# Expert layer of a hybrid block: the gate moved to the hidden rows, the copy of y moved to ScalarE, and the last tile's down product and scatter cut in two column halves

### What does this kernel compute?

```python
gates = g_gate * e_w
expert_id = g_idx * EXPERTS_PER_GROUP + e_idx
dense_gates = jnp.einsum('tk,tke->te', gates, jax.nn.one_hot(expert_id, N_EXPERTS, dtype=f32))
y = jnp.zeros_like(xf)
for e in range(N_EXPERTS):
    hid = jax.nn.silu(xt @ w_g[e]) * (xt @ w_u[e])
    y = y + dense_gates[:, e:e + 1] * (hid @ w_d[e]).astype(f32)
```

### Which lines change?

The gate of a row now multiplies the hidden rows: the instruction that multiplied the up product by the silu (`hid`) takes the gate column as a third factor. ScalarE copies y out of PSUM unchanged into `ysb` at the end of each pass of the loop, where VectorE multiplied it before. Of the last tile, TensorE makes the columns 0 to 511 of the down product first and then the columns 512 to 1023; ScalarE copies each half when it is complete, and GpSimd adds each half to the output with an indirect DMA of its own. A wait of VectorE ahead of the loop (`pad_stored`) is left out.

```diff
--- before.py
+++ after.py
@@ -353,6 +353,9 @@
         ht_evac = sem("ht_evac")
         gcol_ready = sem("gcol_ready")
         y_ready = sem("y_ready")
+        last_y = sem("last_y")
+        last_index = sem("last_index")
+        last_ready = sem("last_ready")
 
         NI = NM * NB
         slope = [2.0 ** (-8.0 * (hh + 1) / NM) for hh in range(NM)]
@@ -630,8 +633,17 @@
                 next_rows(g + 2)
                 add_rows(g)
             add_rows(nt1)
-            add_rows(nt1 + 1)
-            pool.wait_ge(scattered, nt1 * 16 + 32)
+
+            pool.wait_ge(scattered, nt1 * 16 + 16)
+            nc.gpsimd.tensor_copy(idx_s[:, 0:1], ltok[:, bass.ds(nt1, 1)]).then_inc(last_index, 1)
+            pool.wait_ge(last_index, 1)
+            for s in range(2):
+                pool.wait_ge(last_ready, s + 1)
+                nc.gpsimd.indirect_dma_start(
+                    out=out, out_offset=bass.IndirectOffsetOnAxis(ap=idx_s[:, 0:1], axis=0),
+                    in_=ysb[:, s * HALF:(s + 1) * HALF], in_offset=None, compute_op=ALU.add,
+                    element_offset=s * HALF).then_inc(scattered, 16)
+            pool.wait_ge(scattered, nt1 * 16 + 48)
             pool.wait_ge(gathered, nt1 * 16 + 32)
 
 
@@ -875,6 +887,11 @@
                 act.wait_ge(ht_done, g)
                 A(hTh[:, :, :].rearrange("p k n -> p (k n)"), ps[:, 6, :], ACT.Copy).then_inc(ht_evac, 1)
 
+            def y_out(g):
+                act.wait_ge(part_used[2], g * NC)
+                act.wait_ge(scattered, g * 16)
+                A(ysb[:], y_ps, ACT.Copy).then_inc(y_ready, 1)
+
             x_evac(1)
             silu(0)
             x_evac(2)
@@ -901,7 +918,12 @@
                 with act.If(first != 0):
                     for c in range(NC):
                         high(2, c, e, g * NC + (c + 1 - NC))
+                y_out(g)
             h_evac(nt)
+            act.wait_ge(scattered, nt * 16)
+            for s in range(2):
+                act.wait_ge(last_y, s + 1)
+                A(ysb[:, s * HALF:(s + 1) * HALF], ps[:, 4 + s, :], ACT.Copy).then_inc(last_ready, 1)
 
 
         @block.vector
@@ -1265,24 +1287,18 @@
                                 hTh[:, :, :].rearrange("p k n -> p (k n)").bitcast(F32), ALU.subtract).then_inc(hT_lo, 1)
 
             def hidden(g):
+
+                V.tensor_copy(gcol[:, 0:1], lgate[:, bass.ds(g, 1)] if not isinstance(g, int) else lgate[:, g:g + 1]).then_inc(gcol_ready, 1)
+                dve.wait_ge(gcol_ready, g + 1)
                 dve.wait_ge(sil_ready, g + 1)
                 dve.wait_ge(part_used[1], g * NC + NC)
-                V.tensor_tensor(hid[:], ps[:, 1, :], sil[:], ALU.mult).then_inc(hid_ready, 1)
-
-            def gated(g):
-
-                V.tensor_copy(gcol[:, 0:1], lgate[:, bass.ds(g - 1, 1)]).then_inc(gcol_ready, 1)
-                dve.wait_ge(gcol_ready, g)
-                dve.wait_ge(part_used[2], g * NC)
-                dve.wait_ge(scattered, g * 16)
-                V.tensor_scalar(ysb[:], y_ps, gcol[:, 0:1], None, ALU.mult).then_inc(y_ready, 1)
+                V.scalar_tensor_tensor(out=hid[:], in0=ps[:, 1, :], scalar=gcol[:, 0:1], in1=sil[:], op0=ALU.mult,
+                                       op1=ALU.mult).then_inc(hid_ready, 1)
 
             x_low(1)
             for j in range(3):
                 for c in range(2 if j == 0 else 0, NC):
                     low(j, c, c + 1)
-                if j == 0:
-                    dve.wait_ge(pad_stored, 16)
             hidden(0)
             x_low(2)
             nt = dve.value_load(tiles_i[0:1, 0:1], min_val=NE, max_val=MAX_TILES)
@@ -1307,10 +1323,7 @@
                 with dve.If(first != 0):
                     for c in range(NC):
                         low(2, c, e * NC + (c + 1))
-                gated(g)
-                dve.wait_ge(y_ready, g)
             h_low(nt)
-            gated(nt)
 
 
         @block.tensor
@@ -1610,7 +1623,13 @@
             pe.wait_ge(hid_ready, nt)
             hidden_transposed()
             pe.wait_ge(hT_lo, nt)
-            product(2, (4, 5), (hTh, hTl), NE * NC - NC + 1)
+            pe.wait_ge(lo_ready[2], NE * NC)
+            for s in range(2):
+                for n in range(KE):
+                    for a, w in ((0, whi), (0, wlo), (1, whi)):
+                        last = mm_(ps[:, 4 + s, :], (hTh, hTl)[a][:, n, :], w[2 * NC + n][:, s, :],
+                                   start=(n == 0 and a == 0 and w is whi), stop=(n == KE - 1 and a == 1))
+                last.then_inc(last_y, 1)
 
 
 _NAMES = ['x', 'norm1_g', 'w_in', 'conv_w', 'conv_b', 'w_gate_a', 'b_gate_a', 'w_gate_x', 'b_gate_x',
```

### Where does the old version spend its time?

How to read it: one execution, slowest core, us unless ns; L and a number is a source line. 1 busy time by engine, 2 the same in 40 slices (tenths; PEclk the granted TensorE clock), 3 DMA queues, 4 the chain that set the end, 5 groups by cost and what they waited for, 6 DMA issues and landing times.

```text
span 1001.5 us, 13326 instructions
## 1 busy us (share of the span) xinstructions
PE 924.9 (92%) x4399; PEld 754.1 (75%) x4400; DVE 655.8 (65%) x879; ACT 507.0 (51%) x741; POOL 123.3 (12%) x163
## 2 busy tenths in 40 slices
PE   4999999999999987999956999999999999999983
PEld 3877767776878876888845788888888888888872
DVE  6655547877839998333247586868776767777650
ACT  7365556343248887232233455646464646566620
POOL 1000000111200110100000011212121212121211
PEclk8999999999999998999975999999999999999996
DMA  8111111448639800443263696979889796969722
GB/s 255 56 43 43 42 43 49 141 143 215 155 105 249 168 2 1 169 148 126 105 231 107 207 325 203 369 237 336 290 285 344 241 364 211 379 196 377 222 42 42
DMA packets 91429, 181.86 MB, mean 182 GB/s; under 512 B 12886, under 2 KB 33411, under 8 KB 91395
## 3 DMA queue, kind: packets, MB, share of 16 engines
q1 hardware_dynamic: 81634, 146.80, 43.5%
q0 software_dynamic: 9760, 34.61, 13.5%
HBM read 150.98 MB, written 30.41 MB: 181 GB/s over the span
## 4 chain that ended last, share of the span: by engine, by line
PE 82%; DVE 6%; ACT 6%; issue 3%; DMA 1%; SPq 0%; POOL 0%; DVEq 0%; ACTq 0%; POOLq 0%
PE ps L1581 40%; PE ps L1336 16%; PE ps L1435 9%; PE ps L1419 4%; PE ps L1565 2%; ACT pr L805 2%; PE ps L1508 1%; DVE pr L1079 1%; PE ps L1469 1%; PE ps L1372 1%; PE ps L1452 1%; PE ps L1588 1%; PE ps L1483 1%; DMA xs_a<-in_x 1%; ACT wT L771 1%
## 5 line engine op out<-in xcount | busy, mean ns | idle before, releaser
L1124 DVE TENSOR_TENSOR wlo<-raw,whi 128x1024 fp32r<-128x1024 f32 x192 | 225.0, 1220 | 48.8 <-ACT whi L851 26.0
L851 ACT ACTIVATE whi<-raw 128x1024 fp32r<-128x1024 f32 x192 | 197.7, 1058 | 75.6 <-PE ps L1581 74.4
L1581 PE MATMUL ps<-whi,xTh 128*128 128x512 f32 x384 | 153.9, 401 | 4.8 <-DVE xTl L1259 4.8
L1581 PE MATMUL ps<-whi,xTl 128*128 128x512 f32 x384 | 152.1, 396 | 0.0
L1581 PE MATMUL ps<-wlo,xTh 128*128 128x512 f32 x384 | 151.1, 393 | 0.0
L1336 PE MATMUL ps<-hnTh,wih 128*128 128x512 f32 x256 | 109.1, 426 | 0.0
L1336 PE MATMUL ps<-hnTl,wih 128*128 128x512 f32 x256 | 101.9, 398 | 0.0
L1336 PE MATMUL ps<-hnTh,wil 128*128 128x512 f32 x256 | 101.7, 397 | 0.0
L1581 PEld LDWEIGHTS ps<-whi,xTh 128*128 128x128 f32 x384 | 72.8, 189 | 20.4 <-DVE xTl L1259 2.8
L1581 PEld LDWEIGHTS ps<-whi,xTl 128*128 128x128 f32 x384 | 72.7, 189 | 16.4
L1581 PEld LDWEIGHTS ps<-wlo,xTh 128*128 128x128 f32 x384 | 72.8, 190 | 15.8
(11 more groups left out here) (279 smaller groups left out, 1600.4 us busy)
## 6 DMA issues: line engine op xcount, KB each, us to landing
raw<-in_w_expert_gate SPq DMA_DIRECT2D x64, 512.0 KB, 6.6
raw<-in_w_expert_up SPq DMA_DIRECT2D x64, 512.0 KB, 5.9
raw<-in_w_expert_down SPq DMA_DIRECT2D x64, 512.0 KB, 8.2
wraw<-in_w_in SPq DMA_DIRECT2D x20, 512.0 KB, 4.6
qk_rows<-st_hi POOLq DMA_DIRECT2D x16, 256.0 KB, 2.4
qk_rows<-st_lo POOLq DMA_DIRECT2D x16, 256.0 KB, 3.2
qs<-qk_rows SPq DMA_DIRECT2D x8, 512.0 KB, 10.0
kh<-qk_rows SPq DMA_DIRECT2D x8, 512.0 KB, 11.9
```

Of the source, the lines that this page charges most:

```text
L851: A(whi[NC * j + c][:].rearrange("p k n -> p (k n)"), raw[:, j, c, :], ACT.Copy).then_inc(hi_ready[j], 1)
L1124: V.tensor_tensor(wlo[NC * j + c][:].rearrange("p k n -> p (k n)"), raw[:, j, c, :], whi[NC * j + c][:].rearrange("p k n -> p (k n)").bitc ...
L1581: last = mm_(ps[:, bank, :], lhs[a][:, n, :], rhs, start=(n == 0 and a == 0 and w is whi), stop=(n == (KD, KD, KE)[j] - 1 and a == 1))
```

### How long did it take before?

| | before |
|---|---|
| time, median of 3 | 1002.72 us (1001.27 to 1003.47) |
| profiled execution: time, span | 1003.28 us, 1001.5 us |
| TensorE busy | 924.9 us (92%) |
| VectorE busy | 655.8 us (65%) |
| ScalarE busy | 507.0 us (51%) |
| GpSimd busy | 123.3 us (12%) |
| mean granted TensorE clock | 0.964 |

### Faster or slower?

The edit hardly moved the run time (-0.34%).

| | before | after |
|---|---|---|
| time, median | 1003.10 us (1000.94 to 1003.82, 8 runs) | 1000.57 us (997.32 to 1000.98, 8 runs) |
| profiled execution: time, span | 1003.28 us, 1001.5 us | 1000.61 us, 998.8 us |
| VectorE busy | 655.8 us | 627.6 us |
| ScalarE busy | 507.0 us | 528.5 us |
| mean granted TensorE clock | 0.964 | 0.967 |

The ratio of after to before is 0.9966, with a 95% interval of 0.9955 to 0.9976: 3.4 us faster, between 2.4 and 4.5. The medians alone differ by 2.5 us, near the lower end.

What follows compares the result with a forecast made beforehand. The prediction took TensorE to bound the loop and the serial tail to hold the gain: 1.3 + 0.5 + 0.7 + 0.4 + 1.0 = 3.9 us, giving 998.8 us, between 997.0 and 1000.8.

Steps and rivals of the forecast that it cites:

- nothing from the loop: Loop: TensorE is the bound at 100.00 of 100 us; VectorE's and ScalarE's changed work fits in idle time, no gain.
- first two terms: Tail at TensorE: 1.3 us from the last down product starting earlier and 0.5 us from a shorter half-speed stretch.
- the others: Tail behind TensorE: 0.7 us from a half copy, 0.4 us at GpSimd, 1.0 us from the smaller last scatter.
- 1.3 us from the earlier start of the last product: Tail: hTl waits for ScalarE instead of VectorE's y, so the last down product starts near 976.4 instead of 977.77.
- 0.5 us from a shorter half-speed stretch: Last product: shorter TensorE wait saves 0 to 2.6 us; 0.5 counted, as the first half waits for the previous scatter.
- 0.7 us from a half copy: Behind TensorE in the tail: a whole y of 1.28 us becomes a half copy of 0.58, gaining 0.7 us.
- 0.4 us at GpSimd: Last scatter's start: half of GpSimd's 0.8 us wait after y may go, as the index is already there.
- the clock term: Last product: 0.5 us counted for a shorter half-speed stretch, limited by the first half waiting for the previous scatter.
- 1.0 us from half the bytes: Last scatter: it carries half the bytes, so 1 us comes off its 6.1 us to landing.
- the rival: Each pass's turn: y copy delays weight highs, TensorE waits 0.3 us in 23 passes, 6.9 us; slower kernel given 0.04.

### Why was the prediction right?

The forecast was 3.9 us from the tail and nothing from the loop, 998.8 us. The change gained 3.4 us (ratio 0.9966, interval 0.9955 to 0.9976) and came out at 1000.57 us, near the upper end of the forecast range (1000.8). The main cause is the order of work on VectorE. The last low part hTl, for which TensorE waits, stood behind VectorE's 1.28 us y of the tile before. With y on ScalarE, hTl starts 0.16 us after the last weight part instead of 1.69, and TensorE's wait falls from 4.42 to 2.89 us. The scatter of the tile before, on which the last copy into `ysb` has to wait, also starts 1.8 us sooner (3.05 instead of 4.88 us into the tail), as the y that it carries is ready sooner. With the gate on the hidden rows and y on ScalarE, but the last product, copy and scatter left whole, the tail, from the start of the last hidden transposes to the end, fell from 28.75 to 26.11 us, and the kernel took 1001.55 us (ratio 0.9983, interval 0.9974 to 0.9993). With the whole change the tail was 25.40 us. With the last product and scatter in column halves, but y still on VectorE, the time did not change measurably (ratio 0.9995, interval 0.9980 to 1.0011).

The sum of the forecast came close in part by luck: its first two terms came out 0.60 us too small together, and the others 1.15 us too large.

- **Nothing from the loop: right.** TensorE was busy for 100.00 of 100 us in both kernels, while VectorE gave up 28.2 us of busy time in all and ScalarE took on 21.5. From TensorE's restart at the entry of the loop to the last transposes, profiles without a drop of the clock took 411.34 us before and 411.05 or 411.34 with y on ScalarE.
- **1.3 us from the earlier start of the last product: 1.53 measured.** The y copy on ScalarE took 1.00 us, not the 1.16 taken from two half copies. hTh and the last weight part then ended within 0.13 us of each other (976.11 and 975.98), so this order had little more to give.
- **0.5 us from a shorter half-speed stretch: 0.87 between the profiles.** The clock stood at 0.50 for about 6.8 us before, 1.55 us of them inside TensorE's wait, and for 3.4 us after. With TensorE's wait at 4.4 us the last product took 8.24 and 8.68 us in two profiles of the kernel before and 7.38 us with only the column halves; with the wait at 2.89 us it took 7.37 or 7.38 in three kernels. The Trainium skill, "TensorE: Matmul & The Clock Gate", section "What's actually happening", says that the number of slow matmuls varies from run to run of the same kernel; these traces agree. So this term lay between 0 and 1.3 us. The length of the wait did not set it alone, and three looks at each length don't settle how often it falls which way. How much of the 0.87 us is due to the change is not shown.
- **0.7 us from a half copy plus 0.4 us at GpSimd: 0.38 measured for the two. This is the step that was mis-sized.** The second half copy ended at 984.89, but GpSimd had started the first scatter only at 984.20 and could start the second at 986.07. The first was late because its copy had to wait until the scatter of the tile before had landed and let go of the buffer (982.84). The prediction named that wait only for the clock term and did not follow it to the second scatter.
- **1.0 us from half the bytes: 0.57 between the profiles.** From the start of the last scatter to the end of the span whole rows took 13.28 to 13.65 us in five profiles (mean 13.39) and half rows 12.55 to 12.73 us in three (mean 12.63), 0.76 us apart. The Trainium skill, "DMA: Bandwidth & Descriptors", section "Anatomy of one DMA — SWDGE (gpsimd) path", gives a transfer a fixed part and bytes over 436 GB/s; an estimate by it is 0.60 us for the 262,144 bytes left out. The traces agree with it roughly: single pairs of these profiles give differences of 0.55 to 1.10 us.
- **What the changed tail is bound by.** In the changed kernel, 12 extra matmuls with an unused result kept TensorE busy in its wait and the clock at 1.00 over the last product. The product ended 1.53 us sooner, but the tail only 0.24 us. With 18 such matmuls in the kernel before, the tail became 1.7 to 2.2 us shorter. The change has moved the bound from TensorE to the scatter of the tile before and GpSimd's two issues. With both halves in one scatter the tail was 25.53 us, so the cut of the scatter itself is worth about 0.1 us.

Against the rival, that ScalarE's y copy would delay the weight high parts and make TensorE wait in each pass: TensorE waited in the expert stage only once at the entry (2.5 us, as before) and once for the last hTl.

What stays open: the timed gain with the tail left whole, 1.7 us (0.7 to 2.6), lies below the 2.64 us of its trace, of which 0.87 us is the half-speed stretch. The start of the tail moved by up to 3.5 us between the profiles (970.64 to 974.12 us), and by 1.4 us between two of the same kernel, so a single trace and a median need not agree closer than that. The runs with extra matmuls, with one scatter, and the second look at the kernel before are one execution each.

### What carries over to other kernels?

Where one tile's last step waits in an in-order queue behind another tile's finishing work, try to move the finishing work to another engine. Here TensorE restarted 1.53 us sooner for an instruction of 1.28 us, once, at the drain, although VectorE was busy for only 65% of the span. Before cutting a last store in two to overlap it, ask what holds the first piece: here it was a buffer still being read by the store before, and the second piece then queued behind the first one's issue. When a tail has two chains of nearly equal length, a gain on one ends at the other: extra matmuls that kept TensorE's clock up were worth 1.7 to 2.2 us before this change and 0.24 us after it.

### What did the hardware show?

- An indirect scatter of 128 rows held GpSimd for 1.56 to 1.58 us with whole rows of 1024 columns and for 1.55 to 1.56 us with half rows; two back to back started 1.86 to 1.87 us apart. Cutting the scatter by columns doubled its issue cost.
- Copying 128 x 1024 float32 out of PSUM took 1.00 to 1.02 us on ScalarE, where VectorE's multiply by a column took 1.28; for 512 columns it was 0.60 against 0.75.
- With the same wait of 2.46 us ahead of it the clock fell to 0.50 at the loop entry in some executions and not in others, in the same kernel too (1.00 and 0.64 on average from 561 to 565 us). In the tail, a wait of 2.89 us was followed by a fall 0.1, 1.2 and 1.5 us after TensorE had restarted, in the middle of its matmuls.
- Where the clock of the tail fell inside TensorE's wait it stayed at 0.50 for 6.8 us (two profiles); where it fell with the restart or behind it, for 3.4 us (four profiles). In that product the short stretch cost 1.5 to 1.6 us and the long one 2.4 to 2.9 us against 5.8 us at full clock.
